# Opening of a two-layer mixer kernel: a gain row spread by TensorE, weights issued with the first x, 14 halo columns left out

## The chip, the cores and the metric

One Trainium2 chip, eight cores, one launch. The metric is the device time in microseconds of the slowest core. The cores share no data: each computes 2048 of the 16384 tokens (batch 2 x 8192) through both layers, after 32 tokens of halo that it computes again. Each core has TensorE (matmuls into PSUM), VectorE, ScalarE, GpSimd and SyncE (SP, which only issues transfers). x and the results move by SP's DMA queue, all weights by GpSimd's, since they are cast from f32 to bf16 on the way.

## The reference

```python
def reference(x, pre_norm, w_in, conv_w, conv_b, w_pool, pool_scale, w_out, post_norm):
    for l in range(2):
        hn = rmsnorm(x, pre_norm[l])                       # D = 1024
        proj = einsum('bsd,dc->bsc', hn, w_in[l])          # 3072 columns: b, c, h, z_a, u, z_b of 512 each
        y_a = b_a * causal_conv3(c_a * h_a, conv_w[l], conv_b[l]) * silu(z_a)
        y_b = multiscale_pool(u_b, w_pool[l], pool_scale[l]) * silu(z_b)   # trailing means over 2, 4, 8, 16
        out = einsum('bsc,cd->bsd', concatenate([y_a, y_b]), w_out[l])
        x = x + rmsnorm(out, post_norm[l])
    return x
```

The convolution looks 2 tokens back and the pooling 15, hence a halo of 16 tokens per layer.

## The kernel before

**Tiles.** The 2080 tokens of a core are cut into five tiles of 416, 384, 384, 512 and 384 (`WIDTHS`). A tile has parts: of tile 0 part 0 is the 32 halo tokens and parts 1 to 3 are 128 tokens each; the other tiles have parts of 128. The channels are cut into four blocks j of 128 (`NJ`). All projections give channels by tokens: a group is eight matmuls over the 1024 input channels, with 128 x 128 weights and the tile's tokens as columns.

**The plan.** `plan_stages()` writes one list of stages by hand, and every engine walks it in this order, does its own share of each stage and waits on semaphores for the others. `put` appends stages; `group` appends a matmul group, counts every entry of `due` down by one and puts those that reach zero. The names are (stage, layer, part or block, tile):

- LX: SP asks for the x of a tile (tile 0: part 1, then the halo part, 2, 3). LQ: GpSimd asks for one of the six 128-channel pieces of block 0's w_in (256 KB as bf16; U, C, H, ZB, Z, B). LW: the same for a whole later block, in a DMA of 512 KB (u, z_b) and one of 1024 KB (c, h, z, b). LO: a half of w_out. LG: a row of gains, stored 128 times.
- PQ: ScalarE's sum of squares of a part (L602). PR: GpSimd's root of it (L817, L820). XT: VectorE's product with root and gain, to bf16 (L678). TR: TensorE's eight transposes of it (L538) and ScalarE's copy to `xs` (L607), in tiles 0 and 1 of layer 0; elsewhere a DMA transpose by SP.
- BU, AC, AH, BZ, AZ, AB: the projections u, c, h, z_b, z_a, b of a block (L522). BP: the pooling matmul (L562), which reads w_pool. AT: the convolution's taps. UH: the head of u.
- OM: a half of the output projection of a part (L581); OR: the root of its norm; OX: VectorE's residual sum (L779).
- WM: warm-up matmuls of 128 columns into a bank that nobody reads (L543).

PSUM has eight banks, and a group takes them in turn, waiting until the group eight before it has been read.

Layer 0 begins with tiles 0 and 1 alternating by block: (block 0, tile 0), (block 0, tile 1), (block 1, tile 0) and so on; then come whole tiles. Before BU of block 0, `wait_xs` asks for all parts of the tile. The x of tile 2 is asked for when block 1's weights have landed (L455).

In the opening the order on GpSimd is root of part 1, root of the halo part, LQ U and C, root of 2, LQ H, root of 3, LQ ZB, root of (0, tile 1), LQ Z, root, LQ B with all of w_pool, root, LW 1; on TensorE the transposes of tile 0 with 8, 10, 10 and 6 warm-up matmuls between, then BU, TR of tile 1's part 0, AC, TR, AH, TR, BZ, AZ, BP, AB. On ScalarE the squares of tile 1's parts stand between the copies of tile 0's transposes.

Of the kernel before, what the change touches and what calls it, by code (L numbers as in the profile page):

```python
# [231 lines left out]
def build_nc():  # L232
# [4 lines left out]
    w_pool = nc.dram_tensor("w_pool", [DEPTH, 128, 4, 128], F32, kind="ExternalInput").ap()  # L237
# [36 lines left out]
    with contextlib.ExitStack() as es:  # L274
# [18 lines left out]
        wpool_sb = sb("wpool", [128, DEPTH, 4, 128], BF16)  # L293
# [33 lines left out]
        ones_set = sem("ones_set")  # L327
        ident_set = sem("ident_set")
# [118 lines left out]
        with nc.Block() as block:  # L447
            @block.sync
            def _(e):
                n = 0  # L450
                for s in plan:
                    kind, l, p, i = s
                    if kind == "LX":
                        if i == 2:
# [34 lines left out]
            def _(e):  # L489
# [14 lines left out]
                def wait_xs(l, i):  # L504

                    for p in range(len(PARTS[i])):
                        if by_pe(l, i):
                            e.wait_ge(xs_copied, nTR[("TR", l, p, i)])
                        else:
                            e.wait_ge(*turn_of(("XT", l, p, i)))  # L510

                def project(s, q):
                    l, j, i = s[1:]
                    first = blocks_of(l, i)[0]
                    if j == first and q == Q_U:
                        wait_xs(l, i)
# [3 lines left out]
                    f = first_in(l, i) if q in (Q_C, Q_H, Q_U) else first_out(l, i)  # L520
# [8 lines left out]
                for s in plan:  # L529
                    kind, l, b, i = s  # L530
                    fi, fo = first_in(l, i), first_out(l, i)
                    if kind == "TR":
# [7 lines left out]
                        mm.then_inc(group_done, 1)  # L540
                    elif kind == "WM":
# [14 lines left out]
                    elif kind == "BP":  # L556
# [406 lines left out]
```

## Time and profile before

| | |
|---|---|
| median of 3 runs | 489.75 us (489.08 to 492.31) |
| the profiled execution | 488.96 us |
| its span on the slowest core (6) | 487.4 us |
| spans of the eight cores | 484.6 to 487.4 us |
| TensorE busy | 465.5 us, 96% of the span |
| VectorE, ScalarE, GpSimd busy | 67%, 40%, 38% |
| moved by DMA | 43.58 MB, of it 17.04 MB by GpSimd's queue (counted as bf16) |

The span runs from the first to the last instruction of a core. Busy time of TensorE counts pipelined matmuls, whose single durations overlap: eight matmuls of 416 columns that show 1.57 us together start about 0.17 us apart.

### The profile page before, as it was taken

Reading aid. Unit: us, or ns where it says so; the run is one execution under the profiler, and the core shown is the slowest. Engines: PE = TensorE matmul, PEld = TensorE weight load, DVE = VectorE, ACT = ScalarE, POOL = GpSimd, SP = SyncE. Lnnn points to the kernel's source line nnn. Section 1 sums busy time; section 2 is a strip of 40 time slices with the busy share of each in tenths; the row PEclk is TensorE's granted clock in tenths of the full one; section 3 lists DMA queues with packets and bytes.
Section 4 is the critical chain, followed back from the end, with each engine's and each line's share of the span. In section 5 each row is a group of like instructions: output and inputs, shape, how many; then the busy total and the mean of one; then the engine's idle time right before and its main releaser. Section 6 shows DMA issues by size and latency. Waiting matters only on the chain.

```text
span 487.4 us, 9483 instructions; the slowest of 8 cores (484.6 to 487.4 us)
## 1 busy us (share of the span) xinstructions
PE 465.5 (96%) x2545; PEld 251.5 (52%) x2578; DVE 328.8 (67%) x490; ACT 193.4 (40%) x416; POOL 187.4 (38%) x348
## 2 busy tenths in 40 slices
PE   1789999999999999999999999999999999999995
PEld 1555555555554444555555555555555444455552
DVE  1445577876866666877677768768667568666756
ACT  4643333353434333453343344434344333333334
POOL 2832233554424533353244336425543443222110
PEclk9999999999999999999999999999999999999999
DMA  7999995392300002015889568122221032101114
GB/s 220 193 167 168 216 206 80 75 260 34 33 14 22 2 22 66 0 29 96 140 138 157 101 120 123 63 66 66 86 67 45 22 67 65 44 1 46 44 44 172
DMA packets 37043, 43.58 MB, mean 89 GB/s; under 512 B 28896, under 2 KB 29152, under 8 KB 35584
## 3 DMA queue, kind: packets, MB, share of 16 engines
q0 software_dynamic: 3728, 17.04, 21.8%
q1 hardware_dynamic: 33264, 25.95, 20.6%
q8 instruction: 22, 0.36, 0.3%
q14 instruction: 29, 0.24, 0.2%
HBM read 44.75 MB, written 8.39 MB: 109 GB/s over the span
## 4 chain that ended last, share of the span: by engine, by line
PE 89%; DMA 4%; issue 2%; POOL 2%; DVE 2%; ACT 1%; DVEq 0%; SPq 0%; ACTq 0%; POOLq 0%
PE bank L522 65%; PE bank L581 22%; DMA wpool<-w_pool 2%; PE bank L562 1%; DMA xh_sb<-x_in 1%; POOL pre L817 1%; POOL win L797 1%; POOL pre L820 1%; DVE x_sb L779 0%; DVE s L726 0%; ACT squares L649 0%; DVE og L766 0%; ACT L658 0%; ACT squares L602 0%; ACT c L621 0%
## 5 line engine op out<-in xcount | busy, mean ns | idle before, releaser
L522 PE MATMUL bank<-xs,win 128*128 128x384 bf16 (+3 forms) x1912 | 352.5, 339 | 1.5 <-DMA win<-w_in 1.1
L522 PEld LDWEIGHTS bank<-xs,win 128*128 128x128 bf16 x1920 | 188.0, 98 | 153.7 <-issue 3.6
L581 PE MATMUL bank<-wout,y 128*128 128x512 bf16 (+1 forms) x503 | 118.2, 379 | 1.3
L867 POOL TENSOR_TENSOR y<-c,sz 128x384 bf16<-128x384 f32 (+2 forms) x40 | 43.1, 1078 | 161.9 <-DVE c L709 147.9
L766 DVE TENSOR_TENSOR og<-bank,gpost 128x512 f32<-128x512 f32 (+1 forms) x66 | 45.3, 688 | 56.1 <-ACT squares L649 55.2
L581 PEld LDWEIGHTS bank<-wout,y 128*128 128x128 bf16 (+1 forms) x528 | 51.5, 98 | 57.9 <-issue 0.3
L649 ACT ACTIVATE squares<-bank 128x512 bf16<-128x512 f32 (+1 forms) x66 | 39.2, 594 | 90.6 <-PE bank L581 90.4
L621 ACT ACTIVATE c<-ch,par_sb 128x384 f32<-128x384 f32 (+2 forms) x40 | 29.2, 729 | 113.1 <-DVE ch L691 113.1
L702 DVE SCALAR_TENSOR_TENSOR c<-ch,par_sb,c 128x384 f32<-128x384 f32 (+2 forms) x80 | 51.5, 644 | 21.6 <-ACT c L621 17.5
L678 DVE SCALAR_TENSOR_TENSOR xt<-x_sb,pre,gpre 128x1024 bf16<-128x1024 f32 x32 | 41.0, 1281 | 14.4 <-POOL pre L820 14.3
L726 DVE TENSOR_TENSOR s<-u 128x384 f32<-128x384 f32 (+11 forms) x40 | 26.6, 665 | 29.2 <-ACT u L631 29.2
L642 ACT ACTIVATE sz<-bank 128x384 f32<-128x384 f32 (+2 forms) x80 | 39.5, 502 | 14.7 <-PE bank L522 14.3
L850 POOL COPY ccarry<-ch 128x2 f32<-128x2 f32 x32 | 19.8, 620 | 64.6 <-DVE ch L691 64.0
L779 DVE SCALAR_TENSOR_TENSOR x_sb<-og,post,x_sb 128x1024 f32<-128x1024 f32 (+1 forms) x33 | 41.1, 1247 | 0.1
L726 DVE TENSOR_TENSOR s<-s 128x384 f32<-128x384 f32 (+11 forms) x60 | 36.1, 602 | 6.2
L631 ACT ACTIVATE u<-bank 128x384 f32<-128x384 f32 (+3 forms) x40 | 20.6, 516 | 47.3 <-PE bank L522 47.3
L602 ACT ACTIVATE squares<-x_sb 128x1024 bf16<-128x1024 f32 x32 | 33.6, 1049 | 3.6 <-DMA x_sb<-x_in 3.6
L820 POOL TENSOR_TENSOR pre<-pre,power 128x1 f32<-128x1 f32 (+1 forms) x34 | 29.8, 876 | 5.0
L756 DVE SCALAR_TENSOR_TENSOR y<-bank,par_sb,sz 128x384 bf16<-128x384 f32 (+2 forms) x40 | 25.6, 639 | 7.5 <-PE bank L581 4.5
L733 DVE SCALAR_TENSOR_TENSOR pb<-s,u 128x384 bf16<-128x384 f32 (+2 forms) x40 | 24.5, 613 | 7.1 <-DVE s L726 6.1
L709 DVE TENSOR_TENSOR c<-c,bank 128x384 f32<-128x384 f32 (+2 forms) x40 | 23.0, 576 | 8.4 <-PE bank L522 8.2
L614 ACT ACTIVATE c<-bank 128x384 f32<-128x384 f32 (+3 forms) x40 | 20.4, 511 | 14.2 <-PE bank L522 14.0
(43 smaller groups left out, 197.1 us busy)
## 6 DMA issues: line engine op xcount, KB each, us to landing
x_sb<-x_in SPq DMA_DIRECT2D x16, 512.0 KB, 11.6
o<-x_sb SPq DMA_DIRECT2D x15, 512.0 KB, 2.6
win<-w_in POOLq DMA_DIRECT2D x7, 1024.0 KB, 13.4
wout<-w_out POOLq DMA_DIRECT2D x4, 1024.0 KB, 30.0
win<-w_in POOLq DMA_DIRECT2D x7, 512.0 KB, 7.5
win<-w_in POOLq DMA_DIRECT2D x6, 256.0 KB, 10.1
gpre<-gains SPq DMA_DIRECT2D x2, 512.0 KB, 5.3
gpost<-gains SPq DMA_DIRECT2D x2, 512.0 KB, 18.6
```

The source lines that it names most:

```text
L522: mm = e.matmul(b[:, f:w], lhsT=win_sb[j][:, q, k, :], rhs=xs_of(l, i)[:, k, f:w], start=(k == 0), stop=(k == KC - 1))
L581: mm = e.matmul(bank[0:rows, :], lhsT=y_of(l, i)[:, k, at:at + rows], rhs=wout_sb[:, h, k, :], start=(k == order[0]), stop=(k == order[-1]))
L602: e.activation(out=squares_sb[0:rows, :], in_=x_of(b, i), func=AF.Square, scale=1.0 / 32, accum_out=pre_sb[0:rows, nPQ[s] - 1, 0:1]).then_ ...
L642: e.activation(out=sz_sb[n % 3][:, fo:w], in_=bank_of(s)[:, fo:w], func=AF.Silu).then_inc(silu_done, 1)
L649: e.activation(out=squares_sb[0:rows, HALF * (b % 2):HALF * (b % 2) + HALF], in_=bank_of(s)[0:rows, :], func=AF.Square, scale=1.0 / 32, ac ...
L678: e.scalar_tensor_tensor(out=xt_sb[n % 2][0:rows, :], in0=x_of(b, i), scalar=pre_sb[0:rows, q - 1, 2:3], op0=ALU.mult, in1=gpre_sb[0:rows, :],
L702: e.scalar_tensor_tensor(out=c_sb[n % 2][:, fo:w], in0=ch_sb[n % 2][:, tap + fo:tap + w], scalar=pc(base + PC_CW + tap * 4 + b), op0=ALU.mult,
L726: e.tensor_tensor(out=dst[:, at:UH + w], in0=src[:, at:UH + w], in1=src[:, at - h:UH + w - h], op=ALU.add).then_inc(add_done, 1)
L766: e.tensor_tensor(out=og_sb[n % 2][0:rows, HALF * h:HALF * h + HALF], in0=bank_of(s)[0:rows, :], in1=gpost_sb[0:rows, HALF * h:HALF * h + ...
L779: e.scalar_tensor_tensor(out=x_of(b, i)[:, cols], in0=og_sb[n % 2][0:rows, cols], scalar=post_sb[0:rows, n - 1, 3:4], op0=ALU.mult, in1=x_ ...
L820: e.tensor_tensor(out=st[:, 2:3], in0=st[:, 1:2], in1=power_sb[0:rows, :], op=ALU.pow).then_inc(pre_rstd, 1)
L867: e.tensor_tensor(out=y_of(l, i)[:, b, fo:w], in0=c_sb[n % 2][:, fo:w], in1=sz_sb[z % 3][:, fo:w], op=ALU.mult).then_inc(ya_done, 1)
```

## The change

**The first gain.** Before, the first gain came as 128 equal rows (512 KB). Now SP asks for one row (4 KB) ahead of all x, into a buffer not yet in use (`grow_of`), and TensorE multiplies it by a row of ones in f32 (stage GB, two matmuls of 512 columns into banks 5 and 6), from which VectorE copies it into `gpre`.

**Weights.** LQ U waits for x part 1 and stands with LQ C ahead of all norms on GpSimd; H follows the halo part's norm, and ZB, Z, B the norm of part 3. w_pool has another layout and two DMAs (LP): 32 KB for block 0 ahead of ZB, the rest after AZ of (0, tile 0). LW 1 follows the norm of part 0 of tile 1; LW 2, LW 3 and LO come 3 to 5 groups later in the plan.

**x of tile 1** is asked for once the weights of c have landed. Its squares stand on ScalarE behind all copies of tile 0's transposes, those of parts 0 and 1 ahead of BU of tile 0 and those of part 2 behind it.

**Warm-up** is 20 matmuls ahead of GB, 40 behind it, and 8, 12, 10, 4 among the transposes.

**First BU** is split: columns 0 to 287 need parts 0 to 2 only, the rest part 3.

**Columns.** AC and AH of tile 0, with ScalarE's copy of c and VectorE's product, begin 2 columns ahead of the first output column (14 in layer 0, 30 in layer 1), not 16 ahead.

**Tail.** Behind the last block OX is put one group earlier.

```diff
-            due.append([3 if blocks_left else 2, ("OX",) + part])
+            due.append([3 if blocks_left else 1, ("OX",) + part])
...
+    def first_block():
+
+        group(("BU", 0, 0, 0))
+        put(("PQ", 0, 2, 1), ("PR", 0, 2, 1))
+        group(("AC", 0, 0, 0))
+        put(("TR", 0, 0, 1))
+        group(("AH", 0, 0, 0))
+        put(("XT", 0, 2, 1), ("TR", 0, 1, 1), ("AT", 0, 0, 0))
+        group(("BZ", 0, 0, 0))
+        group(("AZ", 0, 0, 0))
+        put(("TR", 0, 2, 1), *[("UH",) + b for b in following.pop(0)])
+        group(("BP", 0, 0, 0))
+        group(("AB", 0, 0, 0))
+
     put(("LX", 0, 0, 0), ("LX", 0, 0, 1), ("UH",) + blocks[0])
+    put(("WM", 0, 20, 0), ("GB", 0, 0, 0), ("LQ", 0, Q_U, 0), ("LQ", 0, Q_C, 0))
     early(1, 0)
+    put(("WM", 0, 40, 0))
     early(0, 0)
-    put(("LQ", 0, Q_U, 0), ("LQ", 0, Q_C, 0))
+    put(("LQ", 0, Q_H, 0))
     early(2, 0)
-    put(("LQ", 0, Q_H, 0), ("PQ", 0, 3, 0), ("PR", 0, 3, 0))
-    put(("TR", 0, 1, 0), ("WM", 0, 8, 0), ("TR", 0, 0, 0), ("WM", 0, 10, 0), ("XT", 0, 3, 0), ("PQ", 0, 0, 1))
-    put(("TR", 0, 2, 0), ("WM", 0, 10, 0), ("LQ", 0, Q_ZB, 0), ("PR", 0, 0, 1), ("PQ", 0, 1, 1))
-    put(("TR", 0, 3, 0), ("WM", 0, 6, 0), ("XT", 0, 0, 1), ("LQ", 0, Q_Z, 0), ("PR", 0, 1, 1), ("LQ", 0, Q_B, 0))
-    put(("XT", 0, 1, 1), ("PQ", 0, 2, 1), ("PR", 0, 2, 1), ("LW", 0, 1, 0))
-    due.append([1, ("TR", 0, 0, 1)])
-    due.append([1, ("XT", 0, 2, 1)])
-    due.append([2, ("TR", 0, 1, 1)])
-    due.append([2, ("LW", 0, 2, 0)])
-    due.append([3, ("LW", 0, 3, 0)])
-    due.append([3, ("TR", 0, 2, 1)])
-    due.append([4, ("LO", 0, 0, 0)])
-    due.append([9, ("LO", 0, 1, 0)])
+    early(3, 0)
+    put(("TR", 0, 1, 0), ("WM", 0, 8, 0), ("TR", 0, 0, 0), ("WM", 0, 12, 0), ("TR", 0, 2, 0), ("WM", 0, 10, 0))
+    put(("TR", 0, 3, 0), ("WM", 0, 4, 0))
+    put(("LP", 0, 0, 0), ("LQ", 0, Q_ZB, 0), ("LQ", 0, Q_Z, 0), ("LQ", 0, Q_B, 0))
+    early(0, 1)
+    put(("LW", 0, 1, 0))
+    early(1, 1)
+    due.append([5, ("LP", 0, 1, 0)])
+    due.append([5, ("LW", 0, 2, 0)])
+    due.append([7, ("LW", 0, 3, 0)])
+    due.append([9, ("LO", 0, 0, 0)])
+    due.append([12, ("LO", 0, 1, 0)])
...
+        def first_conv(l, i):
+
+            return first_out(l, i) - CH if i == 0 else 0
...
+                        if i == 1:
+                            e.wait_ge(d_w0[Q_C], 16)
+                        if i == 0:
+                            e.dma_start(out=grow_of, in_=gains[0, 0, 0:1, :]).then_inc(d_grow, 16)
...
-                            if i == 0 and p == 1:
-                                e.dma_start(out=gpre_sb[:], in_=gains[0, 0, :, :]).then_inc(d_gpre, 16)
-                        if i == 1:
+                        if i == 0:
                             e.dma_start(out=par_sb[:], in_=par[:, :]).then_inc(d_par, 16)
...
-                    f = first_in(l, i) if q in (Q_C, Q_H, Q_U) else first_out(l, i)
+                    f = {Q_U: first_in, Q_C: first_conv, Q_H: first_conv}.get(q, first_out)(l, i)
+                    if q == Q_U and (l, j, i) == (0, 0, 0):
+                        last = PARTS[i][-1][0]
+                        for k in range(KC):
+                            e.matmul(b[:, f:last], lhsT=win_sb[j][:, q, k, :], rhs=xs_of(l, i)[:, k, f:last],
+                                     start=(k == 0), stop=(k == KC - 1))
+                        wait_part(l, len(PARTS[i]) - 1, i)
+                        f = last
...
+                    elif kind == "GB":
+                        e.wait_ge(d_grow, 16)
+                        e.wait_ge(one_set, 1)
+                        for h in range(2):
+                            e.matmul(banks[5 + h][:, :], lhsT=one_of, rhs=grow_of[:, HALF * h:HALF * h + HALF],
+                                     start=True, stop=True).then_inc(g_spread, 1)
...
+                    if kind == "GB":
+                        for h in range(2):
+                            e.wait_ge(g_spread, h + 1)
+                            e.tensor_copy(out=gpre_sb[:, HALF * h:HALF * h + HALF],
+                                          in_=banks[5 + h][:, :]).then_inc(g_copied, 1)
...
                     if kind == "LQ":
+                        if b == Q_U:
+                            e.wait_ge(d_x[0][1], 16)
                         e.dma_start(out=win_sb[0][:, b, :, :], in_=w_in[0, 0, :, b, :, :]).then_inc(d_w0[b], 16)
-                        if b == Q_B:
-                            e.dma_start(out=wpool_sb[:],
-                                        in_=w_pool.rearrange("l c g d -> c l g d")).then_inc(d_wpool, 16)
+                    elif kind == "LP":
+                        at = slice(1, DEPTH * NJ) if b else slice(0, 1)
+                        e.dma_start(out=wpool_sb[:, at, :], in_=w_pool[:, at, :]).then_inc(d_wpool[b], 16)
```

## Rows read from the trace of the kernel before

**Rows 1.** The page: busy time, share and instructions; DMA by slice; the chain's engines.

```profile
PE 465.5 (96%) x2545; PEld 251.5 (52%) x2578; DVE 328.8 (67%) x490; ACT 193.4 (40%) x416; POOL 187.4 (38%) x348
...
DMA  7999995392300002015889568122221032101114
...
PE 89%; DMA 4%; issue 2%; POOL 2%; DVE 2%; ACT 1%; DVEq 0%; SPq 0%; ACTq 0%; POOLq 0%
```

**Rows 2.** Timeline, TensorE, core 6: start us, duration us, instruction, [idle before <- releaser].

```profile
13.02 1.25 PE L543 MATMUL bank<-ones 128*128 128x128 bf16 x10
...
20.09 2.93 PE L522 MATMUL bank<-xs,win 128*128 128x416 bf16 x8 [1.12 <-DMA win<-w_in]
...
26.03 1.57 PE L522 MATMUL bank<-xs,win 128*128 128x416 bf16 x8
```

**Rows 3.** The chain that ended last, in order of time: start us, us, what.

```profile
20.77 11.16 DMA wpool<-w_pool
...
32.17 0.33 PE bank L562
...
40.58 8.23 PE bank L522 x48
```

**Rows 4.** Timeline of TensorE on core 0 and on core 4.

```profile
core 0 of [0, 1, 2, 3, 4, 5, 6, 7], span 487.0 us
...
30.90 0.33 PE L562 MATMUL bank<-pb,wpool 128*128 128x400 bf16 x1 [0.37 <-DMA wpool<-w_pool]
...
19.24 1.57 PE L522 MATMUL bank<-xs,win 128*128 128x416 bf16 x8 [1.13 <-DMA win<-w_in]
```

**Rows 5.** Timeline, the other engines, core 6, 0 to 42 us.

```profile
1.06 0.40 SPq L459 DMA_DIRECT2D x_sb<-x_in  x1
...
6.00 1.06 ACT L602 ACTIVATE squares<-x_sb 128x1024 bf16<-128x1024 f32 x1 [3.17 <-DMA x_sb<-x_in]
...
8.40 1.28 DVE L678 SCALAR_TENSOR_TENSOR xt<-x_sb,pre,gpre 128x1024 bf16<-128x1024 f32 x1 [8.40 <-POOL pre L820]
...
11.09 1.31 POOL L797 DMA_DIRECT2D win<-w_in  x2
...
16.29 0.93 POOL L817 TENSOR_SCALAR pre<-pre 128x1 f32<-128x1 f32 x1
...
18.42 1.02 ACT L607 ACTIVATE xs<-bank 128x1024 bf16<-128x1024 bf16 x1 [0.22 <-PE bank L538]
...
20.17 0.60 POOL L797 DMA_DIRECT2D win<-w_in  x1
...
41.75 1.66 SPq L459 DMA_DIRECT2D x_sb<-x_in  x3
```

**Rows 6.** DMA issues at 4.9, 11.1, 20.2, 41.7, 225 us: KB, us to landing.

```profile
x_sb<-x_in SPq DMA_DIRECT2D x1, 512.0 KB, 12.2
...
win<-w_in POOLq DMA_DIRECT2D x1, 256.0 KB, 8.9
...
win<-w_in POOLq DMA_DIRECT2D x1, 256.0 KB, 9.7
...
x_sb<-x_in SPq DMA_DIRECT2D x1, 512.0 KB, 11.5
...
win<-w_in POOLq DMA_DIRECT2D x1, 512.0 KB, 6.9
```

**Rows 7.** Timeline, core 6, the last 6 us of the span.

```profile
481.59 1.28 DVE L779 SCALAR_TENSOR_TENSOR x_sb<-og,post,x_sb 128x1024 f32<-128x1024 f32 x1
...
482.78 0.68 DVE L766 TENSOR_TENSOR og<-bank,gpost 128x512 f32<-128x512 f32 x1
483.00 0.20 ACT L660 ACTIVATE post<-post 128x1 f32<-128x1 f32 x1
```

**Rows 8.** DMA queues of 46 to 51 us: packets, MB, share of 16 engines.

```profile
q0 software_dynamic: 114, 0.57, 67.0%
q1 hardware_dynamic: 113, 0.45, 29.5%
```

More of the change, by code:

```diff
@@ L193, in plan_stages @@
     for j in range(NJ):
-        block(0, j, 0, [], third[j - 2] if j >= 2 else [])
+        if j == 0:
+            first_block()
+        else:
+            block(0, j, 0, [], third[j - 2] if j >= 2 else [])
         block(0, j, 1, out[0:4] if j == NJ - 1 else [], third[2] if j == NJ - 1 else [], first=True)
@@ L236, in build_nc @@
     w_out = nc.dram_tensor("w_out", [DEPTH, 2, 128, KC, HALF], F32, kind="ExternalInput").ap()
-    w_pool = nc.dram_tensor("w_pool", [DEPTH, 128, 4, 128], F32, kind="ExternalInput").ap()
+    w_pool = nc.dram_tensor("w_pool", [128, DEPTH * NJ, 128], F32, kind="ExternalInput").ap()
     gains = nc.dram_tensor("gains", [DEPTH, 2, 128, D], F32, kind="ExternalInput").ap()
@@ L292, in build_nc @@
         wout_sb = sb("wout", [128, 2, KC, HALF], BF16)
-        wpool_sb = sb("wpool", [128, DEPTH, 4, 128], BF16)
+        wpool_sb = sb("wpool", [128, DEPTH * NJ, 128], BF16)
         par_sb = sb("par_sb", [128, NPAR], F32)
@@ L320, in build_nc @@
         d_wout = [sem(f"d_wout{h}") for h in range(2)]
-        d_wpool = sem("d_wpool")
+        d_wpool = [sem(f"d_wpool{n}") for n in range(2)]
         d_par = sem("d_par")
+        d_grow = sem("d_grow")
+        g_spread = sem("g_spread")
+        g_copied = sem("g_copied")
         d_gpre = sem("d_gpre")
@@ L327, in build_nc @@
         ones_set = sem("ones_set")
+        one_set = sem("one_set")
         ident_set = sem("ident_set")
@@ L360, in build_nc @@
         ya_done = sem("ya_done")
+        grow_of = og_sb[0][0:1, :]
+        one_of = sz_sb[0][0:1, 0:128]
         def first_in(l, i):
             return HALO // 2 * l if i == 0 else 0
+        def first_conv(l, i):
+            return first_out(l, i) - CH if i == 0 else 0
         def first_out(l, i):
@@ L502, in weights, with wait_part @@
                         e.wait_ge(d_wb[j], 16 * (l + (j > 0)))
[L504 to L510, printed above, removed]
+                def wait_part(l, p, i):
+                    if by_pe(l, i):
+                        e.wait_ge(xs_copied, nTR[("TR", l, p, i)])
+                    else:
+                        e.wait_ge(*turn_of(("XT", l, p, i)))
                 def project(s, q):
@@ L515, in project @@
                     if j == first and q == Q_U:
-                        wait_xs(l, i)
+                        for p in range(len(PARTS[i]) - ((l, j, i) == (0, 0, 0))):
+                            wait_part(l, p, i)
                     weights(l, j, q)
@@ L559, in _ @@
                         w = WIDTHS[i]
-                        e.wait_ge(d_wpool, 16)
+                        e.wait_ge(d_wpool[min(l * NJ + b, 1)], 16)
                         e.wait_ge(pb_done, n)
-                        e.matmul(bank[:, fo:w], lhsT=wpool_sb[:, l, b, :], rhs=pb_sb[n % 2][:, fo:w], start=True,
+                        e.matmul(bank[:, fo:w], lhsT=wpool_sb[:, l * NJ + b, :], rhs=pb_sb[n % 2][:, fo:w], start=True,
                                  stop=True).then_inc(group_done, 1)
@@ L591, in _ @@
                     kind, l, b, i = s
-                    fi, fo, w = first_in(l, i), first_out(l, i), WIDTHS[i]
+                    fi, fc, fo, w = first_in(l, i), first_conv(l, i), first_out(l, i), WIDTHS[i]
                     base = l * PL
@@ L613, in _ @@
                             e.wait_ge(ya_done, n - 2)
-                        e.activation(out=c_sb[n % 2][:, fi:w], in_=bank_of(s)[:, fi:w],
+                        e.activation(out=c_sb[n % 2][:, fc:w], in_=bank_of(s)[:, fc:w],
                                      func=AF.Copy).then_inc(c_copied, 1)
@@ L674, in _ @@
                         e.wait_ge(pre_rstd, q)
-                        e.wait_ge(d_gpre, 16 * (l + 1))
+                        if l == 0:
+                            e.wait_ge(g_copied, 2)
+                        else:
+                            e.wait_ge(d_gpre, 16)
                         if n > 2:
@@ L690, in _ @@
                                 e.wait_ge(csaved, nCS[old])
-                        e.tensor_tensor(out=ch_sb[n % 2][:, CH + fi:CH + w], in0=c_sb[n % 2][:, fi:w],
-                                        in1=bank_of(s)[:, fi:w], op=ALU.mult).then_inc(ch_done, 1)
+                        e.tensor_tensor(out=ch_sb[n % 2][:, CH + fc:CH + w], in0=c_sb[n % 2][:, fc:w],
+                                        in1=bank_of(s)[:, fc:w], op=ALU.mult).then_inc(ch_done, 1)
                     elif kind == "AT":
@@ L785, in _ @@
                 e.memset(ones_sb[:], 1.0).then_inc(ones_set, 1)
+                e.memset(one_of, 1.0).then_inc(one_set, 1)
                 e.memset(power_sb[:], -0.5).then_inc(power_set, 1)
@@ L946 @@
     w_in, w_out = _lay_w_in(w_in), _lay_w_out(w_out)
-    w_pool = np.ascontiguousarray(np.asarray(w_pool, np.float32).transpose(0, 2, 1, 3))
+    w_pool = np.ascontiguousarray(np.asarray(w_pool, np.float32).transpose(2, 0, 1, 3)).reshape(128, DEPTH * NJ, 128)
     gains = _lay_gains(np.asarray(pre_norm, np.float32), np.asarray(post_norm, np.float32))
```

6 lines of the change are left out of this document (3 added, 3 removed).

## The prediction

> **What bounds the kernel now.** I read the page first: TensorE is busy 96% of the span, and the chain of work that ended last is 89% TensorE, 4% DMA [rows 1]. A TensorE-bound kernel gets shorter in three ways only: an earlier start of the unbroken stretch, less TensorE work in it, or a shorter tail. So I went to TensorE's timeline for the start [rows 2]. The reader is to see that the first projection (BU of block 0, tile 0) starts at 20.09 us and, in the chain of work [rows 3], that the last idle piece is the wait for w_pool ahead of the pooling matmul BP, at 32.17. From BP to the end of the span are 487.4 - 32.17 = 455.2 us with next to no idle time. On core 0 BP starts at 30.90 in a span of 487.0, so 456.1 [rows 4]. Hence the span is "time of the first BP + 456", and whatever moves that point moves the end one for one. Core 6 is the slowest only because its BP is the latest; the cores of die 0 stand 0.4 to 0.6 us behind it, so they cap what core 6 alone can give back.
>
> Next the timelines of the other engines and the DMA issues [rows 5, 6], to see what sets BP. First x landed and squared from 6.00, u's and c's weights issued at 11.09 behind the norm of the halo rows on GpSimd, u's weights landed 8.9 later (20.0: this is what BU waited for), b's weights issued 20.17 and landed 9.7 later (29.9), w_pool issued 20.77 and landed 11.2 later (31.9: what BP waited for). The page's DMA slices (12.2 us each) stand at 9 up to some 73 us [rows 1], so this opening is a question of which bytes go first.
>
> **The change, part by part.**
>
> *Gain row.* 512 KB of gpre, second in SP's queue, becomes 4 KB issued first. All x issues keep their places but the first, which moves by one issue, 0.4 us [rows 5]: x part 1 lands at about 6.4 instead of 6.0. From its landing to that of the last x part of tile 1 (issued near 4.9, 12.2 us to landing, 17.1 [rows 6]) there passed 6.25 pieces of 512 KB in 11.1 us: 1.78 us each. So the missing gpre frees 1.8 us of DMA, and tile 0's x is in at about 9.7.
>
> *Spreading it.* Two f32 matmuls of 512 columns and two VectorE copies. No f32 matmul is in the trace. Lower bound, two bf16 ones of 416 columns: 0.4 us; upper, two groups of eight at the slow pace, 2 x 2.8 = 5.6 us [rows 2]. I take 3, since one operand row is all there is. The 20 warm-up matmuls ahead last 2.5 us by 1.25 for ten [rows 2], from 1.7 to 4.2; the copies, by the VectorE product of the same 512 columns, 0.68 each [rows 7]. Gain ready: 6.0 to 11.2, taken 8.6. It must be there when the first norm is, 6.4 + 2.4 = 8.8 (6.00 to 8.40 before [rows 5]). Cost nothing, hidden by that norm; at its upper bound 2.4 us, all inside the slack found below.
>
> *Weights of u and c.* They now wait for x part 1 alone: issued at 6.4 and 7.2, not 11.09. GpSimd is held 1.31 us by them [rows 5] while ScalarE squares for 1.25, so the norm behind them is not late. What is their landing? Upper bound by the slowest landing of this stretch, w_pool's 11.2 [rows 3]: 7.2 + 11.2 = 18.4. Lower, by the 512 KB weight transfer at 225 us, when nothing else moved: 6.9 for the same bytes, 13.3 [rows 6]. Tile 0's x is gone at 9.7, soon after weight data could start, so I take nearer the lower: c at 14.2.
> The Trainium skill ("DMA: Bandwidth & Descriptors", anatomy of the SWDGE path) gives a fixed 2 us plus bytes over 436 GB/s; my estimate from it is about 3.2 us for 512 KB read, or c at 10.4, and the time would be that of the third rival. The trace does not agree: 6.9 us in the quiet stretch.
>
> *x of tile 1 held back until c's weights landed.* This is the new wait. Behind it on SP stand x of tile 2 and g_post, both issued at 41.75 or later before [rows 5]. Before, this x had landed at 17.1. Now it is issued at 14.3 and shares the engines with weights H, ZB, Z, B on GpSimd's queue. Prices: 1.78 us per x part; for one of tile 0's weights (u landed 20.0, b 29.9, five apart) 1.98. From c's landing the DMA has H, three x, w_pool's first 32 KB, ZB, Z, B: 1.98 + 5.35 + 0.25 + 5.94 = 13.5, so b's weights land at 27.7. The last x part lands at the earliest at 14.3 + 4.9 + 2 x 1.78 = 22.8 and at the latest with the last weight, 27.7. Where both queues had work, packets went one for one (114 against 113) [rows 8]; ZB is issued only near 14.7, so the last x should be in the first half: 24.5.
> Then squares and root 2.4, as at 6.00 to 8.40, and 0.5 more, since GpSimd's small steps take up to 0.93 beside a busy VectorE; VectorE's norm 1.28, transposes 0.6, ScalarE's copy 1.02, hand-overs 0.2 [rows 5]: 30.5. Only then are tile 1's xs complete and BU of (block 0, tile 1) may start. Before it started 1.5 us after BP: 33.7 on core 6.
>
> *Is anything else later than 30.5?* BU of tile 0: norms now follow without weight issues between them (some 2.0 us apart), last transpose near 16, BU near 17 (288 of its columns before the last part is in, which hides 1.0 us), AC done at 20 if TensorE is at full pace, AH, BZ, AZ and AB 1.4 us each [rows 2]. The transposes of tile 1 stand between them in TensorE's queue, so TensorE waits there, about 2 us before the first: it has 7 us of projections to place between 17 and 30.5, and the slack is 3 to 4 us. AB waits for b's weights, 27.7, then 1.4: 29.1. ScalarE takes the copies of u and c behind the squares of x parts 1 and 2 of tile 1, another wait from the same source; with its six short pieces behind x part 2 it comes out at 30.5 too.
> *w_pool.* 32 KB first, the remaining 224 KB behind w_in of block 1. BP no longer waits for it: part of the same gain, not to be added.
>
> *Block 1's weights.* Still behind a norm, now of tile 1's first part (issued near 21, before 22.4). Their second half landed at 41.7 before, 11.8 after b's and with w_pool between; now 27.7 + 9.8 = 37.5 to 39. AC of block 1 needs it two groups behind 40.58 [rows 3], at 43.3, and 40.1 now. Hidden, by 1 to 2.6 us. Blocks 2 and 3 and w_out are issued later than before (behind ch and y of block 0), but behind block 1's 1.5 MB in the same queue, which covers them; without that cover a late issue would move their landings by as much.
>
> *14 columns.* AC and AH of tile 0, 2 x 8 matmuls x 14 = 224 columns per block, 8 blocks. A 48-matmul piece of 19456 columns takes 8.23 us [rows 3], 0.42 ns each: 0.095 per block, 0.76 in all, 0.66 of it behind the starting point.
>
> *Tail.* OX of the last norms one group earlier on VectorE. Before, the last output product at 482.78 stood behind an OX of 1.28 us that began at 481.59 [rows 7]; now that OX runs in an idle gap. The last OX is then bound by ScalarE's root, 483.2: gain 0.25, bounds 0 and 0.4.
>
> **The sum.** Core 6 starts 33.7 - 30.5 = 3.2 us earlier, the cores of die 0 (BU at 32.0 to 32.4 before) 1.5 to 1.9. The slowest after is one of these: 487.0 - 1.9 = 485.1, and 0.8 for the spread of landings (BU starts at 19.24 on core 4, 20.09 on core 6), less 0.66 and 0.25: a span of 485.0, that is 2.4 us less. The profiled execution took 488.96, 1.6 more than its span, and the median of the runs is 489.75. I take 2.4 off the median: 487.3.
>
> **Rivals.**
> 1. The new wait eats the gain (other side of no change). If packets of weights go ahead and the last x of tile 1 lands with them at 27.7 or, should u and c land at their upper bound, near 31, BU of tile 1 starts at 33.7 to 37: 490.5 to 494. It decides once the last x lands after 26.5. For: x issued at 41.75 needed 11.5 us for its first part [rows 5, 6]. Against: there several MB of weights were queued, here four small ones. Chance 0.22.
> 2. The clock. TensorE's eight first matmuls took 2.93 us on core 6 and 1.57 on core 4 [rows 2, 4]: 0.35 and 0.17 us for 416 columns, the levels of 1.2 and 2.4 GHz. The 60 early warm-up matmuls bring the full level sooner, but the waits for x of tile 1 leave TensorE idle again. If it falls, AH, BZ, AZ cost 1.4 more each, less 2 of slack: 2.2 more, 489.5. Against: the 1.42 us wait at BP left it up. Chance 0.13. The Trainium skill ("TensorE: Matmul & The Clock Gate", HAM oscillation) says that waits for DMA between bursts of matmuls bring the clock down; no stretch of this trace shows it.
> 3. Weights land early, at the lower bound or below. Then the DMA's whole work sets it: 2.9 + 5.8 + 11.9 + 5.3 + 0.3 = 26.2, AB behind it, BU of tile 1 at 27.7: 2.8 better, 484.5. Chance 0.09.
> 4. No change: the start moves, but block 1's weights come no earlier than before on the DMA and AC of block 1 takes the wait, 1.6 us of slack used up and the rest lost: 489.0. Chance 0.06.
> The forecast itself has 0.50, with its own range 486.0 to 488.8.
>
> **Range and chances.** The low end takes in half of rival 3, 485.3; the high end the weaker halves of rivals 1 and 2, 490.8. 1% is 4.9 us and about what a measurement of this kernel can tell from no change. Faster by more needs under 484.85, the better half of rival 3: 0.06. Slower by more needs over 494.65, rivals 1 and 2 together: 0.04. Within 1%: 0.90.
>
> **What would show it.** Right: weights of u and c issued near 6.4, c landed near 14, x of tile 1 issued right behind it; first projection near 17 and at 0.17 us a matmul; TensorE idle ahead of the transposes of tile 1, released by VectorE's norm; first BP free of a DMA wait; BU of (0, tile 1) near 30.5; AC of block 1 without a wait; the final stretch from BP 0.9 shorter. Wrong: c landed at 11 or 18, ScalarE held at the squares of tile 1 until after 26, matmuls of 0.35 us after 20, a DMA wait at block 1, or a gain row later than 8.8.

## The result, and the profile after

| | before | after |
|---|---|---|
| median of the runs on one chip | 490.31 us | 493.89 us (493.19 to 494.77) |
| ratio, 95% interval | | 1.0075 [1.0053, 1.0097] |
| the profiled execution | 488.96 us | 494.51 us |
| its longest span | 487.4 us (core 6) | 493.0 us (core 0) |
| first BP, all cores | 29.28 to 32.17 | 32.87 to 38.22 |
| from first BP to the end, core 0 | 456.1 | 454.8 |

The change costs 0.75%, 3.7 us; 487.3 was predicted, 2.4 us less than before. (The two profiled executions stand 5.6 apart, one each; before's is 1.35 under its median here, after's 0.6 over.) A few executions, of before and of some experiments, ran at a lower granted clock on one die or both and took 9 to 20% longer; they count in the medians, but in no ratio. Below stand the lines of the page of after that answer to [rows 1]:

```profile
PE 474.8 (96%) x2617; PEld 257.9 (52%) x2650; DVE 330.2 (67%) x492; ACT 193.5 (39%) x416; POOL 189.5 (38%) x350
...
PEclk9959999999999999999999999999999999999999
DMA  7999995184100012014889658143331022101114
...
PE 91%; DMA 5%; issue 1%; DVE 1%; ACT 0%; POOL 0%; DVEq 0%; SPq 0%; ACTq 0%; POOLq 0%
```

TensorE's busy share is the same 96%, and its busy time is 9.3 us longer, although 14 columns a time were cut (the two pages are of cores 6 and 0). Some of that is added work (more warm-up matmuls, the two f32 ones); some is the 5 in the third slice of PEclk, 24.7 to 37 us: the granted clock was about half of full there, and the same columns took longer. The 96% alone would have hidden both. Next, the spans by core:

```profile
core 0: 493.0 us, clock 0.984
...
core 3: 492.5 us, clock 0.983
core 4: 487.5 us, clock 0.989
...
core 6: 490.4 us, clock 0.986
```

Before, all clocks stood between 0.995 and 0.998 and core 6 was the slowest. Now the spans follow the first BP of each core: 38.22 on core 0, 37.88 on core 3, 32.87 on core 4, 35.78 on core 6. "The end is the first BP plus a fixed stretch" holds; it is the first BP that came 3.6 to 7.3 us later. Core 3 shows how most plainly. The chain of work on core 3, 0 to 42 us (start, us, what), answers to [rows 3]:

```profile
1.48 4.09 DMA x_sb<-x_in
...
6.93 8.58 DMA win<-w_in
...
15.58 10.06 DMA x_sb<-x_in
```

Three transfers in a row, each waiting for the one before it: x of tile 0, c's weights, x of tile 1. That last one, at 15.58 to 25.65, is the new wait. TensorE's timeline on core 3:

```profile
17.17 1.97 PE L561 MATMUL bank<-xs,win 128*128 128x128 bf16 x16
29.61 1.01 PE L577 MATMUL bank<-ident,xt 128*128 128x128 bf16 x8 [10.47 <-DVE xt L731]
30.42 2.88 PE L561 MATMUL bank<-xs,win 128*128 128x402 bf16 x8
...
37.88 0.33 PE L607 MATMUL bank<-pb,wpool 128*128 128x400 bf16 x1
```

TensorE did its first two projections by 19.1 and then stood idle for 10.5 us. The eight matmuls of AH behind the wait took 2.88 us, 0.36 each, where eight of 416 columns had taken 1.57 at full speed on core 4 [rows 4]. Stretches of the same core (us, length, TensorE busy, granted clock, DMA share, GB/s):

```profile
20.00:24.00 4.00, 0.00 (x0) 0.73 0.93 200
24.00:28.00 4.00, 0.00 (x0) 0.50 0.72 260
28.00:32.00 4.00, 2.39 (x13) 0.50 0.73 110
32.00:36.00 4.00, 4.00 (x20) 0.56 1.09 155
36.00:40.00 4.00, 4.00 (x30) 1.00 1.02 139
```

So two things fall on one another: x of tile 1 arrives late, and while TensorE waits for it the clock falls from 2.4 to 1.2 GHz (granted 0.50), at which the work behind the wait is done until near 36 us.

Why did x take 10 us? The issues on GpSimd, on SP and the wait on ScalarE, core 3:

```profile
13.13 0.60 POOL L856 DMA_DIRECT2D wpool<-w_pool  x1
13.73 1.59 POOL L853 DMA_DIRECT2D win<-w_in  x3
...
15.58 27.58 SPq L493 DMA_DIRECT2D x_sb<-x_in  x6
...
25.73 1.06 ACT L647 ACTIVATE squares<-x_sb 128x1024 bf16<-128x1024 f32 x1 [8.70 <-DMA x_sb<-x_in]
```

(The six x issues are three of tile 1 and three of tile 2.) Weights ZB, Z and B were asked for from 13.73 on, x at 15.58. The DMA queues on core 3 (packets, MB, share of 16 engines) at 18 to 20, 20 to 22 and 22 to 24 us:

```profile
q0 software_dynamic: 87, 0.16, 96.9%
...
q0 software_dynamic: 80, 0.15, 71.5%
q1 hardware_dynamic: 16, 0.07, 10.5%
...
q1 hardware_dynamic: 124, 0.48, 76.1%
q0 software_dynamic: 63, 0.10, 28.5%
```

q0 carries the weights, q1 x. From 15.58 to 20 x moved no packet at all; only from 22 on has it the greater part. It did not share packet for packet with the weights asked before it, as it had at 46 to 51 us [rows 8].

The eight cores fall into two groups. On cores 2, 3, 5 and 6 the weights ZB, Z and B were asked for from 13.7 on, x at 15.6 to 16.2, and the first x was squared at 23.9 to 25.8. On cores 0, 1, 4 and 7 these weights were asked for from 15.4 to 15.8 on, x just before them at 14.8 to 15.4: the first x was squared at 19.4 to 21.6, but the second and third came beside the weights. The slowest core, 0, is of this second group. There the second x, from 15.78 to 27.99, is what the first BP hangs on, and TensorE waits twice, 4.73 us and then (TensorE's timeline, core 0):

```profile
32.06 1.01 PE L577 MATMUL bank<-ident,xt 128*128 128x128 bf16 x8 [2.87 <-DVE xt L731]
```

### The profile page after: what moved, and what is told of

It is laid out like the page before. It is cut to its first block, busy times and chain, and to the rows that moved or that the text cites. A ratio compares the mean times of both kernels' runs of the same rounds, so it can differ in the third digit from the quotient of the medians.

```text
span 493.0 us, 9637 instructions; the slowest of 8 cores (487.5 to 493.0 us)
## 1 busy us (share of the span) xinstructions
PE 474.8 (96%) x2617; PEld 257.9 (52%) x2650; DVE 330.2 (67%) x492; ACT 193.5 (39%) x416; POOL 189.5 (38%) x350
## 3 DMA queue, kind: packets, MB, share of 16 engines
q1 hardware_dynamic: 33122, 25.43, 20.3%
## 4 chain that ended last, share of the span: by engine, by line
PE 91%; DMA 5%; issue 1%; DVE 1%; ACT 0%; POOL 0%; DVEq 0%; SPq 0%; ACTq 0%; POOLq 0%
PE bank L561 66%; PE bank L626 23%; DMA x_sb<-x_in 3%; DMA win<-w_in 2%; PE bank L607 1%; PE bank L577 0%; DVE x_sb L832 0%; DVE xt L731 0%; ACT c L666 0%; DVE og L819 0%; ACT squares L694 0%; DVE c L755 0%; POOL win L853 0%; DVEq L477 0%; DVE y L809 0%
## 5 line engine op out<-in xcount | busy, mean ns | idle before, releaser
L561 PE MATMUL bank<-xs,win 128*128 128x384 bf16 (+5 forms) x1912 | 352.4, 340 | 0.5
L755 DVE SCALAR_TENSOR_TENSOR c<-ch,par_sb,c 128x384 f32<-128x384 f32 (+2 forms) x80 | 51.6, 645 | 21.1 <-ACT c L666 16.2
L687 ACT ACTIVATE sz<-bank 128x384 f32<-128x384 f32 (+2 forms) x80 | 39.5, 502 | 15.6 <-PE bank L561 15.1
L647 ACT ACTIVATE squares<-x_sb 128x1024 bf16<-128x1024 f32 x32 | 33.6, 1050 | 15.3 <-DMA x_sb<-x_in 15.1
L676 ACT ACTIVATE u<-bank 128x384 f32<-128x384 f32 (+3 forms) x40 | 20.6, 515 | 42.1 <-PE bank L561 42.1
L876 POOL TENSOR_TENSOR pre<-pre,power 128x1 f32<-128x1 f32 (+1 forms) x34 | 32.0, 940 | 5.0
L786 DVE SCALAR_TENSOR_TENSOR pb<-s,u 128x384 bf16<-128x384 f32 (+2 forms) x40 | 24.5, 613 | 7.1 <-DVE s L779 6.3
L659 ACT ACTIVATE c<-bank 128x384 f32<-128x384 f32 (+3 forms) x40 | 20.3, 508 | 13.3 <-PE bank L561 12.3
## 6 DMA issues: line engine op xcount, KB each, us to landing
wout<-w_out POOLq DMA_DIRECT2D x4, 1024.0 KB, 23.9
```

The costliest lines, as they stand in the source:

```text
L561: mm = e.matmul(b[:, f:w], lhsT=win_sb[j][:, q, k, :], rhs=xs_of(l, i)[:, k, f:w], start=(k == 0), stop=(k == KC - 1))
L647: e.activation(out=squares_sb[0:rows, :], in_=x_of(b, i), func=AF.Square, scale=1.0 / 32, accum_out=pre_sb[0:rows, nPQ[s] - 1, 0:1]).then_ ...
L687: e.activation(out=sz_sb[n % 3][:, fo:w], in_=bank_of(s)[:, fo:w], func=AF.Silu).then_inc(silu_done, 1)
L755: e.scalar_tensor_tensor(out=c_sb[n % 2][:, fo:w], in0=ch_sb[n % 2][:, tap + fo:tap + w], scalar=pc(base + PC_CW + tap * 4 + b), op0=ALU.mult,
L876: e.tensor_tensor(out=st[:, 2:3], in0=st[:, 1:2], in1=power_sb[0:rows, :], op=ALU.pow).then_inc(pre_rstd, 1)
```

## The experiments

All ratios are to the kernel before, run on the same chip. First the hold, which is SP's wait for c's weights before it asks for x of tile 1: after without it, and before with it alone.

**1. after without the hold.**

```diff
-                        if i == 1:
-                            e.wait_ge(d_w0[Q_C], 16)
```

> The changed kernel without the hold: SP asks for x of tile 1 right behind x of tile 0. Theory H (the hold is the cause: TensorE idles 8 to 10 us ahead of the first transposes of tile 1 and falls to 1.2 GHz): both go, the first BP is at 29 to 31 us instead of 36 to 38, the clock stays at 1.00, and the time is 0 to 3 us below the kernel before (ratio 0.994 to 1.000). Rival W (the weights issued early, w_pool and block 1's weights in their new places are what costs): still 1.005 or more. Rival G (gain row by TensorE, which takes 3.8 us, delays the first norm and all behind it): first BP stays late, about 1.003.

487.49 us, 0.9947 [0.9929, 0.9965]. Taking away one wait turns 0.75% slower into 0.53% faster: the hold costs 6.3 us (1.28% of 490), and the rest of the change gains 2.6, about what I forecast for the whole. First BP at 28.9 to 31.0. TensorE's timeline, core 2:

```profile
21.73 2.84 PE L559 MATMUL bank<-xs,win 128*128 128x402 bf16 x8 [2.90 <-DMA win<-w_in]
...
29.97 0.33 PE L605 MATMUL bank<-pb,wpool 128*128 128x400 bf16 x1
```

Without the hold c's weights come later, and on seven of the eight cores TensorE waits for them, for 1.6 to 2.9 us, not for 10. Behind the waits of 2.4 us and more, on five cores, the matmuls of AC are slowed too: they take 2.0 to 2.8 us, not 1.5.

**2. before with the hold alone** (par, the table of per-channel parameters, is issued behind x of tile 0, as in after).

```diff
+                        if i == 1:
+                            e.wait_ge(d_w0[Q_C], 16)
```

> The kernel before with the hold alone: x of tile 1 waits for c's weights; par moves up behind x of tile 0. c's weights are issued near 11 and land near 20 here, so x of tile 1 is asked for some 5 us later than in the changed kernel. Theory H: slower than the changed kernel, TensorE idle 8 us or more ahead of the first transposes of tile 1 and at 1.2 GHz, 8 to 14 us over the kernel before (ratio 1.016 to 1.028). Rivals W and G: the hold is harmless, ratio 0.998 to 1.003.

497.78 us, 1.0157 [1.0133, 1.018], first BP at 38.3 to 41.3. The hold costs 7.7 us here. TensorE's timeline, core 0:

```profile
30.16 2.84 PE L524 MATMUL bank<-xs,win 128*128 128x416 bf16 x8 [10.75 <-ACT xs L609]
```

In before, ScalarE's squares of tile 1 stand ahead of a copy that the first projection needs, so even that waits. In after nothing of tile 0 stands behind tile 1: two projections are done first. So the hold is dear in both. Whether the new order softens it (6.3 against 7.7 us) is within the intervals of these ratios.

**3. The columns and the tail alone** (before, C and H from `first_conv`, OX due one group earlier).

```diff
-            due.append([3 if blocks_left else 2, ("OX",) + part])
+            due.append([3 if blocks_left else 1, ("OX",) + part])
...
-                    f = first_in(l, i) if q in (Q_C, Q_H, Q_U) else first_out(l, i)
+                    f = {Q_U: first_in, Q_C: first_conv, Q_H: first_conv}.get(q, first_out)(l, i)
```

> The kernel before with only the 14 columns left out of AC and AH of tile 0 (with the copy of c and the product ch) and OX one group earlier in the tail. By the prediction's terms 0.66 + 0.25 us less: the stretch from the first BP to the end 0.9 us shorter, ratio 0.998. If the columns are hidden elsewhere: ratio 1.000 and the same stretch.

489.46 us, 0.9985 [0.9971, 0.9999]: 0.7 us. From BP to the end a core takes 454.6 us on average, where before took 455.7. The two small terms are there together; this run doesn't part them.

**4. Weights asked for behind x.** If what was asked for first goes first, holding w_pool, ZB, Z and B until c's weights have landed must bring x forward.

```diff
+                        if b == 0:
+                            e.wait_ge(d_w0[Q_C], 16)
                         at = slice(1, DEPTH * NJ) if b else slice(0, 1)
```

> The changed kernel, hold kept, but GpSimd also waits for c's weights before it asks for w_pool's first part, ZB, Z and B. In the changed kernel's trace the cores whose GpSimd asked for these at 13.1 to 15.3 us, ahead of SP's x at 15.6, got their first x of tile 1 only 10 us later, the others 6 us later. Theory O (the DMA engines serve what was asked first, so the hold costs most because the weights overtake x): first x squared at 20 to 22 us on all eight cores, and by the third at 26, first BP at 33 to 36, the slow cores gain: ratio 1.001 to 1.005. Rival S (both queues share packet for packet whatever the order, and the late x is due to the amount of data): first x stays at 24 to 26 on some cores, ratio 1.007 or more.

491.18 us, 1.0026 [1.0008, 1.0044]. ScalarE on core 3, and the queues at 18 to 20 us:

```profile
19.12 1.06 ACT L647 ACTIVATE squares<-x_sb 128x1024 bf16<-128x1024 f32 x1 [0.75 <-DMA x_sb<-x_in]
```

```profile
q1 hardware_dynamic: 115, 0.44, 95.8%
q0 software_dynamic: 48, 0.01, 8.8%
```

The first x is squared at 19.1, not 25.7, and at 18.7 to 20.6 on all eight cores (19.4 to 25.8 in after). In the stretch in which x had moved nothing it now has 96%. Asked for at 14.80, x moved its first packets within 1.2 us. That shows the cause of the first x's delay: the order of asking, not the bytes alone. It is not all of the hold's price. The third x is still squared at 25.9 to 29.05, beside those weights, the first BP comes at 30.8 to 34.1, and by the ratios the order is worth 2.4 us of the 6.3. The other 3.9 stay even with the better order, as x is asked for only when c's weights have landed.

**5. x asked for when tile 0's x has landed**, not c's weights.

```diff
                         if i == 1:
-                            e.wait_ge(d_w0[Q_C], 16)
+                            e.wait_ge(d_x[0][3], 16)
```

> The changed kernel with the hold tied to the last x part of tile 0 (landed near 10) and not to c's weights (landed 15 to 16). Theory O: x of tile 1 comes behind the weights of u and c, which were asked at 6 to 8, but ahead of H, ZB, Z, B: c lands at 15 to 17 and x of tile 1 at 15 to 20, TensorE waits little, first BP at 28 to 31, ratio 0.992 to 0.997, as without the hold or up to 1 us better. If any hold costs: 1.000 or more.

487.65 us, 0.9963 [0.9946, 0.9979]. x asked for at 10.1 to 11.3, first squared at 18.4 to 20.3. Five cores have their BP at 28.5 to 29.5; cores 0, 4 and 6 at 30.6 to 31.2. TensorE on core 6, then on core 3:

```profile
23.03 1.01 PE L577 MATMUL bank<-ident,xt 128*128 128x128 bf16 x8 [3.91 <-DVE xt L731]
23.84 2.89 PE L561 MATMUL bank<-xs,win 128*128 128x402 bf16 x8
...
31.17 0.33 PE L607 MATMUL bank<-pb,wpool 128*128 128x400 bf16 x1
```

```profile
22.45 0.61 PE L577 MATMUL bank<-ident,xt 128*128 128x128 bf16 x8 [2.49 <-DVE xt L731]
22.90 1.52 PE L561 MATMUL bank<-xs,win 128*128 128x402 bf16 x8
...
28.66 0.33 PE L607 MATMUL bank<-pb,wpool 128*128 128x400 bf16 x1
```

The transposes start 0.6 us apart, but on core 6, after a wait of 3.9 us, the eight matmuls of AH take 2.89 us, on core 3, after 2.5, they take 1.52; and BP is 2.5 us apart. Less the 0.6 of the later start, some 1.9 us is the clock's price.

**6. The same with the wait filled:** 40 warm-up matmuls of ones (bank 3) ahead of the first transposes of tile 1.

```diff
-        put(("TR", 0, 0, 1))
+        put(("WM", 0, 40, 1), ("TR", 0, 0, 1))
```

> The kernel that asks for x of tile 1 once tile 0's last x has landed (e6_ask_after_x0), with 40 warm-up matmuls ahead of the first transposes of tile 1. There TensorE idled 2 to 4 us at this place and four of eight cores then ran AH, BZ and AZ at 1.2 GHz, which made them the slowest (spans 485 to 486 against 483 to 484). If the clock is what sets these apart: all cores have first BP at 28 to 29.5 us, the spans lie at 483 to 484.5, ratio 0.990 to 0.994. If x sets them: as e6_ask_after_x0, 0.996.

486.05 us, 0.9942 [0.9924, 0.9959], first BP at 28.2 to 29.0 on all cores, clocks 0.996 to 0.999. The three late cores are gone, though the ratio's interval still overlaps that of experiment 5; core 6:

```profile
19.52 2.40 PE L588 MATMUL bank<-ones 128*128 128x128 bf16 x40
22.65 0.61 PE L577 MATMUL bank<-ident,xt 128*128 128x128 bf16 x8 [0.74 <-DVE xt L731]
23.09 1.52 PE L561 MATMUL bank<-xs,win 128*128 128x402 bf16 x8
...
29.03 0.33 PE L607 MATMUL bank<-pb,wpool 128*128 128x400 bf16 x1
```

**7. after with its wait filled, too short:** 120 and 30 matmuls, in bank 3 as well.

```diff
-        put(("TR", 0, 0, 1))
+        put(("WM", 0, 120, 1), ("TR", 0, 0, 1))
...
-        put(("XT", 0, 2, 1), ("TR", 0, 1, 1), ("AT", 0, 0, 0))
+        put(("WM", 0, 30, 1), ("XT", 0, 2, 1), ("TR", 0, 1, 1), ("AT", 0, 0, 0))
```

> The changed kernel with 120 warm-up matmuls ahead of the first transposes of tile 1 and 30 ahead of the second, in a free bank: the waits stay, only the clock is kept up. If the clock costs its share of the loss (AH, BZ, AZ and transposes at 1.2 GHz cost 3 to 5 us of TensorE, part of it hidden in waits): first BP at 33 to 35 us, 2 to 3 us below the changed kernel (ratio to before 1.001 to 1.004). If the waits alone count: no gain, ratio 1.007 or more.

495.21 us, 1.0091 [1.0063, 1.0118]: no gain. Core 0's BP moved to 34.6, but the late cores 2 and 3 have theirs at 38.65 and 37.79. On core 2 the fill ended 3.5 us before the transposes could start:

```profile
19.55 6.86 PE L588 MATMUL bank<-ones 128*128 128x128 bf16 x120
29.93 1.01 PE L577 MATMUL bank<-ident,xt 128*128 128x128 bf16 x8 [3.51 <-DVE xt L731]
30.73 2.80 PE L561 MATMUL bank<-xs,win 128*128 128x402 bf16 x8
```

The clock fell all the same, and the second fill (1.84 us) then stood in the way. This run couldn't weigh the clock, so the next one fills the wait whole.

**8. after with the wait filled whole:** 190 matmuls, none at the second place.

```diff
-        put(("TR", 0, 0, 1))
+        put(("WM", 0, 190, 1), ("TR", 0, 0, 1))
```

> The changed kernel with 190 warm-up matmuls (10.7 us) ahead of the first transposes of tile 1 and none ahead of the second, so that TensorE does not idle on the cores that get x last. If the clock costs them 2 to 3 us (AH, BZ and AZ at 0.35 us a matmul), first BP on the slow cores at 35 to 36.5 us instead of 37 to 38, and on the others the fill itself is the delay: the slowest core gains 1 to 2 us, ratio 1.003 to 1.006. If x alone sets it: 1.0075 or more.

492.98 us, 1.0067 [1.0045, 1.0088], clocks 0.996 to 0.999. Core 3:

```profile
20.15 10.77 PE L588 MATMUL bank<-ones 128*128 128x128 bf16 x190
...
31.20 1.52 PE L561 MATMUL bank<-xs,win 128*128 128x402 bf16 x8
...
36.16 0.33 PE L607 MATMUL bank<-pb,wpool 128*128 128x400 bf16 x1
```

From the transposes to BP core 3 takes 5.4 us, where after took 8.3; core 6 takes 6.5 for 8.0. So the clock costs 1.5 to 2.9 us on these cores. The kernel is still slower than before, with a full clock, but for most cores that is the fill's doing: on core 3 VectorE's first norm was ready at 25.1, and the fill ended near 30.8. Only on core 6 was the norm (30.2) as late as the fill's end; its BP is at 36.86, 4.7 us behind that of before, so there the late x alone gives the sign. For the others it is an estimate: core 3's BP in after, 37.88, less 2.9 for the clock is 35.0, 4.4 behind before's 30.61. How the whole divides between x and the clock can't be read to better than a microsecond.

**9 to 12. The parts of the gain.** Each takes one part out of experiment 1 (the kernel without the hold).

9: The first gain by DMA again, 512 KB, in SP's queue behind x part 1:

```diff
-    put(("WM", 0, 20, 0), ("GB", 0, 0, 0), ("LQ", 0, Q_U, 0), ("LQ", 0, Q_C, 0))
+    put(("WM", 0, 20, 0), ("LQ", 0, Q_U, 0), ("LQ", 0, Q_C, 0))
...
+                            if i == 0 and p == 1:
+                                e.dma_start(out=gpre_sb[:], in_=gains[0, 0, :, :]).then_inc(d_gpre, 16)
```

> The kernel without the hold (e1_no_hold), with the first gain again as 128 rows by DMA, second in SP's queue, and no spreading by TensorE and VectorE; all else as there. The prediction priced the missing 512 KB at 1.8 us of DMA time: if the DMA sets the start, first BP comes 1 to 2 us later than in e1_no_hold (30.1), ratio 0.997 to 0.999. If the spreading was worth nothing: as e1_no_hold, 0.995.

487.37 us, 0.9958 [0.9942, 0.9973].

10: None of the 60 early warm-up matmuls:

```diff
-    put(("WM", 0, 20, 0), ("GB", 0, 0, 0), ("LQ", 0, Q_U, 0), ("LQ", 0, Q_C, 0))
+    put(("GB", 0, 0, 0), ("LQ", 0, Q_U, 0), ("LQ", 0, Q_C, 0))
...
-    put(("WM", 0, 40, 0))
```

> The kernel without the hold (e1_no_hold), without the 60 early warm-up matmuls. If they buy the full clock for the first projections: BU and AC show 0.35 us a matmul on most cores, first BP up to 1.5 us later, ratio 0.996 to 0.999. If the DMA sets the start whatever the clock: 0.995, as e1_no_hold.

487.0 us, 0.9955 [0.9939, 0.997].

11: All of w_pool behind b's weights, as before:

```diff
-    put(("LP", 0, 0, 0), ("LQ", 0, Q_ZB, 0), ("LQ", 0, Q_Z, 0), ("LQ", 0, Q_B, 0))
+    put(("LQ", 0, Q_ZB, 0), ("LQ", 0, Q_Z, 0), ("LQ", 0, Q_B, 0), ("LP", 0, 0, 0))
...
-                        at = slice(1, DEPTH * NJ) if b else slice(0, 1)
+                        at = slice(0, DEPTH * NJ)
```

> The kernel without the hold (e1_no_hold), with all 256 KB of w_pool behind b's weights, as in the kernel before, and none later. Its price was taken as part of the same gain: if BP waits for it again, first BP comes 1 to 2 us later than in e1_no_hold (30.1) with a DMA wait for w_pool ahead of it, ratio 0.997 to 1.000. If AB's wait for b's weights would have come anyway: 0.995.

486.78 us, 0.9959 [0.9943, 0.9975]; BP waits for w_pool on four cores, by 0.2 to 0.6 us.

12: u's and c's weights asked for behind the halo's norm, at 8.5 to 11.0, as before:

```diff
-    put(("WM", 0, 20, 0), ("GB", 0, 0, 0), ("LQ", 0, Q_U, 0), ("LQ", 0, Q_C, 0))
+    put(("WM", 0, 20, 0), ("GB", 0, 0, 0))
...
-    put(("LQ", 0, Q_H, 0))
+    put(("LQ", 0, Q_U, 0), ("LQ", 0, Q_C, 0))
     early(2, 0)
+    put(("LQ", 0, Q_H, 0))
```

> The kernel without the hold (e1_no_hold), with the weights of u and c asked for behind the norm of the halo rows, as in the kernel before, and H behind the norm of part 2. If their place is what starts TensorE earlier: they are asked 3 us later and land later by up to as much, first BP 1 to 2 us later than 30.1, ratio 0.997 to 1.000. If the amount of data ahead of them sets their landing whatever the moment of asking: ratio 0.995, as e1_no_hold.

485.82 us, 0.9936 [0.9912, 0.996], first BP at 27.95 to 28.95. TensorE on core 6:

```profile
18.47 1.14 PE L555 MATMUL bank<-xs,win 128*128 128x288 bf16 x8 [1.62 <-DMA win<-w_in]
...
20.97 1.52 PE L560 MATMUL bank<-xs,win 128*128 128x402 bf16 x8 [0.91 <-DMA win<-w_in]
...
28.93 0.33 PE L606 MATMUL bank<-pb,wpool 128*128 128x400 bf16 x1
```

All four intervals overlap that of experiment 1, 0.9929 to 0.9965: none of these parts has a price of its own that these runs can tell. The last one missed its expectation of 1 to 2 us later: on core 6 u's weights come later, but c's come closer behind them, the wait at AC is 0.9 us, and AC runs at full pace (1.52 for its eight matmuls; clocks of the cores 0.996 to 0.999). It and experiment 6 have the lowest ratios, 0.6% below before.

## Why the prediction was wrong, step by step

**The step that failed** is in the part on "x of tile 1 held back": "packets went one for one ... so the last x should be in the first half: 24.5". I took the sharing of two long queues at 46 to 51 us [rows 8] for the opening. (There, too, only the packets were one for one; of the engines' time the weights had 67% and x 29.5%.) In the opening x moved nothing at first while weights asked for before it were moving: on core 3 nothing from 15.58 to 20. The last x landed at 27 to 31.8, 2.5 to 7.3 us past my 24.5. The trace of before had shown this with the roles exchanged. The queues of before on core 6, at 12 to 15 us:

```profile
q1 hardware_dynamic: 268, 0.98, 94.7%
```

u's weights had been asked for at 11.09 and still had no packet by 15, because x was ahead of them. I had read their 8.9 us as a duration; it was mostly a place in the order. The Trainium skill ("DMA: Bandwidth & Descriptors", queues, rings and completion order) has a DMA engine take the queue rows it has work for in turn, by packet. The packets of [rows 8] agree with it, and these two stretches of the opening don't, so there the measurement decides. Why the engines took no packet of a queue whose transfers had been issued stays open.

**Which case came true.** Rival 1, on the other side of its point (last x after 26.5), and rival 2 on top of it. I priced rival 2 alone at 489.5 and gave each its own chance, with only 0.04 for a time above 494.65 from both. But one wait causes both: a late x is what leaves TensorE idle, and waits of 2.9 (experiment 1, core 2), 3.5, 3.9 and 10.5 us all had slow matmuls behind them. (Its length alone doesn't settle it: a wait of 2.43 in experiment 1, core 4, had slowed matmuls behind it, one of 2.49 in experiment 5, core 3, had not.) Their sum should have been the high end: rival 1's 490.5 with 2.2 for the clock is 492.7, and its upper 494 needs no clock at all. My range stopped at 490.8 because I took the weaker halves of both. Of the clock I had written that the wait of 1.42 us at BP left it up; that was no evidence for a wait of 5. The Trainium skill ("TensorE: Matmul & The Clock Gate", HAM oscillation) says that waits for DMA between bursts bring the clock down, and the trace of after agrees: granted 0.50 at 24 to 32 us on core 3.

**The slack that went with it.** I had TensorE wait about 2 us ahead of the transposes of tile 1, inside a slack of 3 to 4. It waited 4.7 us on core 0 and 10.5 on core 3. With that my path fails too: I let everything hang on the last x, by BU of (0, tile 1), but AH, BZ, AZ and BP stand in TensorE's queue behind the transposes of the first and second x. On core 3 the first x sets BP, on core 0 the second.

**c's weights** landed at 14.7 to 16.1, predicted 14.2; on core 0 at 15.3, 8.4 us after the issue of 6.96 (6.9 had been my lower bound). That moves x by 0.5 to 1.9 us. It was a size, and the smaller part of the miss. (The 6.9 us belongs to a transfer of 512 KB as bf16, which reads 1 MB. The prediction compares it with 3.2 us, an estimate for half as much, so that comparison overstates the difference.)

**What held.** The first projections ran at about 17 and at full pace, 1.14 us for eight of 288 columns; x of tile 1 was issued right behind c's landing; BP no longer waits for a DMA; block 1's weights make no wait; the stretch behind BP is 0.5 to 1.7 us shorter, 1.1 on average, predicted 0.9, and experiment 3 shows it alone. "BU of (0, tile 1) near 30.5" did not hold: it is near 39.8 on core 0.

**The gain row.** TensorE and VectorE on core 0:

```profile
4.29 3.78 PE L584 MATMUL bank<-og,sz 1*128 1x512 f32 x4
...
8.18 0.69 DVE L718 COPY gpre<-bank 128x512 f32<-128x512 f32 x1 [1.01 <-PE bank L584]
```

3.78 us for the matmuls, taken 3; ready at 8.87, taken 8.6, ahead of the first norm (9.43). It costs nothing, as forecast. But the 1.8 us of DMA that it frees buys nothing that experiment 9 can tell either. The same goes for early weights and split w_pool, from which I drew most of the 3.2 us of core 6. Without the hold the size would have been right (0.53% faster, forecast 0.5%), with no part shown to carry it. What makes experiment 1 faster beyond the 0.7 us of experiment 3, some 1.9 us, stays open: each part was taken out alone, never two together, and the squares of tile 1 behind all copies of tile 0, the split BU and the later weights of the other blocks were never taken out.

## What to carry to other kernels

When a transfer is held back to let another go first, look at what has been asked for in the meantime: on four of the eight cores small weight transfers, asked for some 2 us earlier, went ahead of x, and its first part was squared at 25.7 us instead of 19.1 (core 3). Holding x back costs on its own as well: with the order put right 3.9 of the 6.3 us were still lost. And follow the queue of the bound engine in order: here its wait for the first or the second x set the time, not the last x. Price a wait on TensorE together with the clock behind it, as one case. Better than holding x until the weights had landed was to ask for it at once or when the previous x had landed (6.3 and 5.5 us faster, by the ratios), and where a wait of some microseconds is left, matmuls that fill it nearly to its end keep the clock (0.7 us were left in experiment 6); a fill that ended 3.5 us early (core 2, experiment 7) didn't keep it.

## What had not been expected of the hardware

- A queue whose requests came later moved no packet for over 4 us (15.58 to 20, core 3) while the other one's earlier requests were running, where two long queues had moved packet for packet at 46 to 51 us.
- Two matmuls of one f32 row by 512 columns took 3.78 us, recorded as four; at full pace, eight bf16 ones of 416 columns take 1.57.
- The granted clock had fallen to 0.50 on core 3 during the wait of 10.5 us, and the matmuls stayed slow for some 6 us after TensorE had work again (29.6 to 36), so a wait costs more than its own length. Shorter waits that did this are in experiments 1, 5 and 7.
